# A routed transformer step: earlier clears and logits ahead of the top-k, and a new order of the last expert's second products

## What was changed

1. The table of top-k rows and a small table of constants are cleared ahead of the last sample tile's routing instead of behind its softmax; the cleared columns of `xe` (GpSimd) likewise move to an earlier wait.
2. The first top-k round reads the transposed probabilities in PSUM, where before they were copied to SBUF first.
3. The last sample tile's logits are put before the products of the last conditioning piece (`adaR`, 11), and ScalarE's copy of that piece behind the exponential.
4. The gathered rows' second half (`XS`, 1) is scaled and shifted by ScalarE instead of VectorE, and TensorE waits for it only before the third pair of chunks. The first gather waits for the copy of its slots instead of a later instruction.
5. In the last expert, TensorE does the samples of the first w2 chunk, then takes up all four chunks, does the prompts of all four, then the samples of the other three. The prompt rows' norm, scale and scatter become a chain of their own ahead of the samples' chain.

```diff
--- before.py
+++ after.py
@@ -116,7 +116,7 @@
-    names += [("hT", ST - 1, 0), ("hT", ST - 1, 1), ("adaR", 11), ("logit", ST - 1), ("pS",), ("out", ST, 0), ("out", ST, 1)]
+    names += [("hT", ST - 1, 0), ("hT", ST - 1, 1), ("logit", ST - 1), ("adaR", 11), ("pS",), ("out", ST, 0), ("out", ST, 1)]
@@ -608,10 +613,10 @@
 
             for t in range(ST):
                 save_rows(t)
-            wait_filled(pool, JOB["slotsS",])
+            wait_filled(pool, JOB["o", ST])
             nc.gpsimd.memset(xe[:, :, SLOTS:PADDED], 0.0).then_inc(xe_zeroed, 1)
             pool.wait_ge(xn2_saved, 16 * ST)
-            pool.wait_ge(slots_ready, 1)
+            wait_stored(pool, JOB["slotsS",])
             pool.indirect_dma_start(out=xe_rows[0:CAP_S, :], out_offset=None, in_=xn2_dram[0:SAMPLE, :],
                                     in_offset=bass.IndirectOffsetOnAxis(ap=slot_first_s[0:CAP_S, 0:1], axis=0)).then_inc(gathered, 16)
             save_rows(ST)
@@ -635,14 +640,14 @@
                                     in_offset=bass.IndirectOffsetOnAxis(ap=slot_tok[0:SLOTS, LAST:EXPERTS], axis=0))\
                 .then_inc(last_loaded, 16)
             pool.wait_ge(y_saved, 16 * TILES)
+            pool.wait_ge(last_moved, 1)
+            pool.indirect_dma_start(out=y_prompt.rearrange("b n d -> (b n) d"),
+                                    out_offset=bass.IndirectOffsetOnAxis(ap=slot_out_p[0:CAP_P, LAST:EXPERTS], axis=0),
+                                    in_=last_out_p, in_offset=None).then_inc(last_saved, 16)
             pool.wait_ge(last_scaled, 1)
             pool.indirect_dma_start(out=y_sample.rearrange("b n d -> (b n) d"),
                                     out_offset=bass.IndirectOffsetOnAxis(ap=slot_tok[0:CAP_S, LAST:EXPERTS], axis=0),
                                     in_=last_out[0:CAP_S, :], in_offset=None).then_inc(last_saved, 16)
-            pool.wait_ge(last_moved, 1)
-            pool.indirect_dma_start(out=y_prompt.rearrange("b n d -> (b n) d"),
-                                    out_offset=bass.IndirectOffsetOnAxis(ap=slot_out_p[0:CAP_P, LAST:EXPERTS], axis=0),
-                                    in_=last_out_p, in_offset=None).then_inc(last_saved, 16)
 
 
         @block.tensor
@@ -995,8 +1000,8 @@
                 if t >= 3:
                     route(t - 3)
             route_turn(ST - 1)
+            route(ST - 1)
             ada_product(11)
-            route(ST - 1)
             pe.wait_ge(probs_ready, 1)
             n = JOB["pS",]
             wait_bank_free(pe, n)
@@ -1026,8 +1031,7 @@
                 filled(mm, n)
             route_turn(ST)
             pe.wait_ge(xe_zeroed, 1)
-            for half in range(2):
-                wait_stored(pe, JOB["XS", half])
+            wait_stored(pe, JOB["XS", 0])
 
             def prompt_probs():
                 pe.wait_ge(probs_ready, 2)
@@ -1100,6 +1104,8 @@
                 if first:
                     behind = {(0, 0): lambda: route(ST), (0, 1): prompt_probs, (1, 1): all_slots, (2, 1): prompt_rows}
                     for k2 in range(KT // 2 - 1):
+                        if k2 == 2:
+                            wait_stored(pe, JOB["XS", 1])
                         for which in range(2):
                             w = up_chunk(which, k2)
                             for kt in (2 * k2, 2 * k2 + 1):
@@ -1124,17 +1130,29 @@
                 wait_role_free(pe, "Y_B", expert)
                 for part in range(PARTS - 1):
                     pe.wait_ge(h_turned[part], expert + 1)
-                for i in range(4):
-                    w = down_chunk(i)
-                    if i < 3:
-                        down_sample(i, w)
-                    if i == 0:
-                        pe.wait_ge(h_turned[PARTS - 1], expert + 1)
-                    mm = down_prompt(i, w)
-                    if i < 3:
-                        mm.then_inc(w2_read, 1)
-                role_filled(mm, "Y_B")
-                role_filled(down_sample(3, w), "Y_A")
+                if last:
+                    pieces = [down_chunk(0)]
+                    down_sample(0, pieces[0])
+                    pe.wait_ge(h_turned[PARTS - 1], expert + 1)
+                    pieces += [down_chunk(i) for i in range(1, 4)]
+                    for i in range(4):
+                        mm = down_prompt(i, pieces[i])
+                    role_filled(mm, "Y_B")
+                    for i in range(1, 4):
+                        mm = down_sample(i, pieces[i])
+                    role_filled(mm, "Y_A")
+                else:
+                    for i in range(4):
+                        w = down_chunk(i)
+                        if i < 3:
+                            down_sample(i, w)
+                        if i == 0:
+                            pe.wait_ge(h_turned[PARTS - 1], expert + 1)
+                        mm = down_prompt(i, w)
+                        if i < 3:
+                            mm.then_inc(w2_read, 1)
+                    role_filled(mm, "Y_B")
+                    role_filled(down_sample(3, w), "Y_A")
 
             expert_products(0, first=True)
             with pe.Fori(1, LAST) as expert:
@@ -1351,9 +1369,9 @@
             h2_store(ST - 1)
             scale_rows(ST - 1)
             nc.scalar.activation(stats[:, 157:158], x1_scale[:, 0:1], ACT.Exp)
-            store_ada_rows(11, 12)
             act.wait_ge(max_ready, 1)
             nc.scalar.activation(logits[:, 0:ST], logits[:, 0:ST], ACT.Exp).then_inc(exp_ready, 1)
+            store_ada_rows(11, 12)
             for qd, dst in ((0, gate2_s), (2, gate2_p), (1, gate2_s), (3, gate2_p)):
                 n = JOB["g2", qd]
                 wait_filled(act, n)
@@ -1362,6 +1380,14 @@
                 for rows in strips:
                     ins = nc.scalar.copy(dst[rows], bank(n)[rows])
                 stored(ins, n)
+            act.wait_ge(router_amp_ready, 1)
+            n = JOB["XS", 1]
+            wait_filled(act, n)
+            for j in range(4):
+                kt = 4 + j
+                ins = nc.scalar.activation(xe[:, kt, 0:CAP_S], bank(n)[:, j * CAP_S:(j + 1) * CAP_S], ACT.Identity,
+                                           bias=mod[:, SHIFT2 + kt, 0:1], scale=amp2[:, kt, 0:1])
+            stored(ins, n)
             square(ST)
             h2_store(ST)
             scale_rows(ST)
@@ -1391,15 +1417,21 @@
             act.wait_ge(y_recip, 1)
             nc.scalar.activation(stats[:, 140:140 + TILES], stats[:, 135:135 + TILES], ACT.Sqrt).then_inc(y_rs, 1)
 
+            rows = slice(CAP_S, SLOTS)
+            act.wait_ge(prompt_added, 1)
+            nc.scalar.activation(last_out[rows], last_rows[rows], ACT.Square, accum_out=stats[rows, 150:151]).then_inc(prompt_squared, 1)
+            act.wait_ge(prompt_recip, 1)
+            nc.scalar.activation(stats[rows, 152:153], stats[rows, 151:152], ACT.Sqrt).then_inc(prompt_rs, 1)
+            act.wait_ge(prompt_scaled, 1)
+            nc.scalar.copy(last_out_p, last_out[rows]).then_inc(last_moved, 1)
+            rows = slice(0, CAP_S)
             for half in range(2):
                 act.wait_ge(last_half, half + 1)
-                nc.scalar.activation(last_sq, last_rows[:, half * 512:half * 512 + 512], ACT.Square,
-                                     accum_out=stats[0:SLOTS, 145 + half:146 + half]).then_inc(last_squared, 1)
+                nc.scalar.activation(last_sq[rows], last_rows[rows, half * 512:half * 512 + 512], ACT.Square,
+                                     accum_out=stats[rows, 145 + half:146 + half]).then_inc(last_squared, 1)
                 act.wait_ge(last_squared, half + 1)
             act.wait_ge(last_recip, 1)
-            nc.scalar.activation(stats[0:SLOTS, 148:149], stats[0:SLOTS, 147:148], ACT.Sqrt).then_inc(last_rs, 1)
-            act.wait_ge(last_scaled, 1)
-            nc.scalar.copy(last_out_p, last_out[CAP_S:SLOTS, :]).then_inc(last_moved, 1)
+            nc.scalar.activation(stats[rows, 148:149], stats[rows, 147:148], ACT.Sqrt).then_inc(last_rs, 1)
 
 
         @block.vector
@@ -1707,33 +1739,35 @@
                 nc.vector.tensor_tensor(probs[:, lo:hi, 0:EXPERTS], part, total[:, :, None].to_broadcast([P, n, EXPERTS]), ALU.mult)\
                     .then_inc(probs_ready, 1)
 
-            def top_start(name, work):
-                n = JOB[name,]
-                wait_filled(dve, n)
-                stored(nc.vector.tensor_copy(work, bank(n)[0:EXPERTS, 0:work.shape[1]]), n)
-                wait_stored(dve, n)
-
-            def top_round(work, r):
+            def top_round(work, r, name=None):
 
                 eight = slice(8 * r, 8 * r + 8)
-                link(nc.vector.max(top_val[:, eight], work))
-                nc.vector.max_index(top_at[:, eight], top_val[:, eight], work)
-                link(nc.vector.match_replace(out=work, in_to_replace=top_val[:, eight], in_values=work, imm_value=-1.0))
```

(52 more changed lines are left out.)

## The computation

```python
def rmsnorm(x, w):
    y = x * lax.rsqrt(jnp.mean(x * x, axis=-1, keepdims=True) + EPS)
    return y * w

def ec_moe(x, router_w, w1, w3, w2):          # per token group: N = 512 (sample) or 128 (prompt)
    probs = softmax(xf @ router_w)            # (N, 16)
    cap = 2 * N // 16                         # 64 sample rows, 16 prompt rows for each expert
    gates, idx = lax.top_k(probs.T, cap)
    xe = xf[idx]
    h = silu(einsum('ecd,edf->ecf', xe, w1)) * einsum('ecd,edf->ecf', xe, w3)   # d = 1024, f = 2048
    ye = einsum('ecf,efd->ecd', h, w2) * gates[..., None]
    return zeros.at[idx].add(ye)

def trunk_layer(x, mod, ...):                 # mod: shift, scale and gate rows = silu(c) @ ada_w + ada_b
    x = x + gate1 * (mixed @ w_out)
    h2 = rmsnorm(x, norm2_w) * (1 + scale2) + shift2
    return x + gate2 * ec_moe(h2, ...)

y = rmsnorm(trunk_layer(x, ...), final_norm_w)
```

## Where the time went without the edit

| what | value |
|---|---|
| time, median of 3 runs (lowest to highest) | 1400.8 us (1400.63 to 1402.91) |
| the profiled execution, its time | 1399.78 us |
| the profiled execution, its span | 1398.0 us |
| TensorE busy | 1360.0 us (97%) |
| VectorE busy | 380.0 us (27%) |
| ScalarE busy | 169.1 us (12%) |
| GpSimd busy | 92.9 us (7%) |
| moved by DMA | 470.56 MB, mean 337 GB/s |

### Its profile

The page is one execution under the profiler, slowest core; times in us unless marked ns, Lnnn a source line. Parts: engine busy times, 40 slices in busy tenths (PEclk is TensorE's granted clock), DMA queues, the critical chain, the costliest instruction groups (busy, mean ns, idle before and its releaser), DMA issues.

```text
span 1398.0 us, 24254 instructions
## 1 busy us (share of the span) xinstructions
PE 1360.0 (97%) x10879; PEld 500.5 (36%) x10879; DVE 380.0 (27%) x701; ACT 169.1 (12%) x269; POOL 92.9 (7%) x98
## 2 busy tenths in 40 slices
PE   7999999999899999999999999999999999999995
PEld 3454555655532333333333333333333333333331
DVE  3044154433713031221203022121303212130314
ACT  4343413221210000000000000000000000000011
POOL 0200000000010010100001010000101000000000
PEclk9999999999999999999999999999999999999998
DMA  9533311534739999999999999999999999999993
GB/s 356 185 121 120 128 60 61 188 121 161 282 111 428 417 422 426 419 429 421 428 421 428 421 418 429 420 428 421 428 421 418 430 419 429 420 429 421 422 404 149
DMA packets 57773, 470.56 MB, mean 337 GB/s; under 512 B 5317, under 2 KB 7186, under 8 KB 33162
## 3 DMA queue, kind: packets, MB, share of 16 engines
q1 hardware_dynamic: 50912, 451.51, 77.5%
q0 software_dynamic: 6016, 18.17, 4.3%
q10 hardware_dynamic: 810, 0.37, 0.1%
HBM read 456.66 MB, written 13.37 MB: 336 GB/s over the span
## 4 chain that ended last, share of the span: by engine, by line
PE 94%; DVE 2%; DMA 2%; ACT 1%; issue 1%; SPq 0%; POOLq 0%; POOL 0%; DVEq 0%; ACTq 0%
PE psum L1064 46%; PE psum L1080 15%; PE psum L690 10%; PE psum L1091 8%; PE psum L927 4%; PE psum L742 2%; PE psum L659 2%; DMA ring<-in_exp_w_dram 1%; DMA x<-in_x_prompt_dram 1%; PE psum L680 1%; PE psum L952 1%; PE psum L773 1%; PE psum L852 0%; DVE both L1720 0%; PE psum L865 0%
## 5 line engine op out<-in xcount | busy, mean ns | idle before, releaser
L1064 PE MATMUL psum<-ring,both 128*32 128x512 f32 x6144 | 663.2, 592 | 2.6 <-DMA ring<-in_exp_w_dram 1.4
L1064 PEld LDWEIGHTS psum<-ring,both 128*32 128x32 f32 x6144 | 199.2, 110 | 459.7 <-issue 456.0
L1080 PE MATMUL psum<-ring,both 128*32 128x512 f32 x2048 | 231.4, 592 | 0.0
L1855 DVE TENSOR_TENSOR both<-both,psum 128x512 f32<-128x512 f32 x48 | 50.4, 1050 | 553.7 <-PE psum L1064 553.7
L1378 ACT ACTIVATE both<-psum 128x512 f32<-128x512 f32 x48 | 28.7, 597 | 937.6 <-PE psum L1064 937.6
L690 PE MATMUL psum<-ring,feat 128*128 128x512 f32 x320 | 138.9, 593 | 0.0
L1080 PEld LDWEIGHTS psum<-ring,both 128*32 128x32 f32 x2048 | 66.6, 110 | 153.2 <-issue 153.2
L1091 PE MATMUL psum<-ring,both 128*32 128x512 f32 x1024 | 118.6, 592 | 0.0
L605 POOL DMA_INDIRECT both<-xn_dram,both x45 | 49.5, 1100 | 580.2 <-DVE both L1866 570.8
L690 PEld LDWEIGHTS psum<-ring,feat 128*128 128x128 f32 x320 | 60.2, 190 | 75.2 <-issue 75.0
L1885 DVE SCALAR_TENSOR_TENSOR both<-psum,both 64x512 f32<-64x512 f32 x32 | 24.0, 749 | 180.3 <-PE psum L1091 180.1
(11 more groups left out here) (246 smaller groups left out, 590.1 us busy)
## 6 DMA issues: line engine op xcount, KB each, us to landing
ring<-in_exp_w_dram SPq DMA_DIRECT2D x192, 2048.0 KB, 18.1
ring<-in_ada_w_dram SPq DMA_DIRECT2D x12, 2048.0 KB, 10.9
ring<-in_w_in_dram SPq DMA_DIRECT2D x4, 2048.0 KB, 12.8
ring<-in_w_out_dram SPq DMA_DIRECT2D x2, 2048.0 KB, 9.0
acc_dram<-x POOLq DMA_DIRECT2D x5, 512.0 KB, 2.9
xn_dram<-feat POOLq DMA_DIRECT2D x5, 512.0 KB, 3.5
x<-acc_dram SPq DMA_DIRECT2D x5, 512.0 KB, 17.1
out_dram<-feat SPq DMA_DIRECT2D x5, 512.0 KB, 4.1
```

What stands on the lines that cost most here:

```text
L1064: mm = nc.tensor.matmul(role_bank(role)[f4 * PART:(f4 + 1) * PART, :], xe[:, kt, part * PART:(part + 1) * PART], w[:, kt % 2, f4 * 512:(f4 ...
L1080: mm = nc.tensor.matmul(role_bank("Y_A")[at:at + PART, :], h[:, c, part * PART:(part + 1) * PART], w[:, f, half * 512:(half + 1) * 512], s ...
L1855: role_stored(nc.vector.tensor_tensor(h_rows[:, part, :].rearrange("p (c a) -> p a c", a=PART), silu_h[:, part % 2, :].rearrange("p (a c) ...
```

## Forecast, written ahead of the run

Bounds: a serial chain ahead of the first expert, gapless TensorE between, then TensorE's last products and the last expert's row chain. 7.6 - 2.0 - 1.8 = 3.8 us longer, 1404.6 us; 8 chances in 10 for 1401.8 to 1407.6.

## On the chip

Slower: a run takes 0.58% more time than it did.

The changed kernel takes 1408.99 us (median; 1407.22 to 1411.69), beside 1400.8 us before (1400.63 to 1403.23). The ratio is 1.0058, 95% interval 1.0047 to 1.0068: 8.1 us slower, 6.6 to 9.5. The profiled execution's span is 1407.2 us, before 1398.0.

What follows compares the result with a forecast made beforehand.

Steps and rivals of the forecast that it cites:

- stand of TensorE of 7.6 us: Last expert's second products: TensorE waits for the last w2 chunk, landing at about 1371 us, for up to 7.6 us.
- 2.0 us won at the end: Kernel's end: the add of the prompt rows and the second scatter leave it, about 2.0 us back.
- 1.8 us won at the front: Ahead of the first expert: a shorter serial chain gains 2.6 us at most, estimated 1.8 us, reaching the end whole.
- the clock behind the stand: Last expert, after TensorE's pause: a lower clock would add to the sum; no size given.
- the conditioning piece's 1.92 us: Front: the products of the last conditioning piece leave the serial chain, 1.92 us of the 2.6 us at most.
- the PSUM copy's 0.69 us: Front: the copy out of PSUM goes, 0.69 us of the 2.6 us at most.
- The clears of the tables, moved ahead: Front: nearly hidden already; moved ahead they delay the logits' transposed rows a little; no separate size given.

## Afterwards

### Why the direction was right and the size was not

The forecast was 3.8 us slower, from a stand of TensorE of 7.6 us, less 2.0 us won at the end, less 1.8 us won at the front (everything ahead of and inside the first expert). It came out 8.1 us slower (1400.8 to 1408.99 us), 1.4 us above the top of the range.

**The main cause is the stand for the last w2 chunk, and it was foreseen.** In the last expert the new order takes up all four w2 chunks behind the first chunk's samples. The last of them was issued at 1351.81 us and landed 20.58 us later, at 1372.39, and TensorE stood 7.04 us for it. Before, the same landing time (21.0 us) was hidden, because TensorE came to that chunk last. With the loads of the five tiles of sums, which lie ahead of it in the queue, cut from 2.62 to 0.33 MB and nothing else altered, the wait fell to 1.96 us and the whole loss with it: 1400.26 us, ratio to the kernel before 1.0000. With only the last expert's part of the change the kernel took 1408.7 us, ratio 1.0053. The Trainium skill ("DMA: Bandwidth & Descriptors", section "Two DMAs through the same engine are not ordered") says that descriptors within one queue of a DMA engine start in order; the trace agrees in that the chunk landed 5.1 us sooner when there was less ahead of it, but no run here tells that order from a sharing of the DMA engines' time.

**The step that failed first: the clock behind the stand was named but not counted.** The forecast said that a lower clock after the pause would add to the sum, and put it at nothing. TensorE idled 7 us and came back at a granted clock of 0.50 (1.2 GHz) to about 1378 us; the prompt products took 9.32 us, where at full clock they took 6.86 us with the loads of the sums cut. That is 2.5 us. In that run a stand of 1.96 us left the clock at 1.00. The Trainium skill ("TensorE: Matmul & The Clock Gate", section "Loop structure matters more than you think") warns of matmuls that run cold behind a long wait for a DMA; the products behind the 7.04 us stand agree with it.

**The step that failed second: the 1.8 us at the front did not show.** With the front's part alone the kernel took 1401.36 us, ratio 1.0004 (0.9995 to 1.0014). The forecast took the conditioning piece's 1.92 us and the PSUM copy's 0.69 us as almost all gain. What came in their place:
- The piece did not leave the chain that leads to the top-k. It now stands between the logits and the transposes of the probabilities, where the softmax on VectorE and ScalarE was to hide it, and in all four profiles with this order it took 3.27 to 3.64 us, mostly at half clock (granted 0.50 in the changed kernel), for 1.92 us in the three with the old order. In the changed kernel the transposes started 1.7 us behind the moment when the probabilities were ready (359.60 for 357.90), in the kernel before 0.06 us (357.70 for 357.64).
- The clears of the tables, moved ahead, held up the copy of the transposed rows by 0.5 us (it started 1.68 us behind the start of the rows' transposes for 1.17; the other kernels with the clears ahead agree). With the clears put back behind the softmax the gather was issued 1.4 us sooner than before, but the products behind the prompt rows started only 0.36 us sooner. With the piece put back ahead of the logits it ran at full clock, but the gather came closer behind a weight load and took 5.3 us to land for 3.7. Each of these two is one execution.
- None of these three fronts, the whole one and the two with a part put back, can be told from the kernel before by its time (ratios 1.0004, 1.0002, 1.0002). Stretches at half clock lie at other places from profile to profile, even for the same instructions: with the old front the first chunk took 3.64 us in one execution and 5.34 in another, and with the new front the logits took 3.11 us in one and 2.00 in another, behind the same pause of 1.39 us. For the whole front the interval allows a gain of 0.7 us at most, so the 1.8 us are excluded; how the parts share in what is left is below what these runs resolve, and stays open.

**What was right.** The gain at the end: the prompt rows' chain and scatter left it, and the span ended 14.86 us behind TensorE's last product for 17.44, a gain of 2.6 us (forecast 2.0). The stand was 7.04 us (forecast up to 7.6).

**The sum, as measured:** 7.04 us for the stand, 2.46 us for the clock behind it, less 2.58 us won at the end, make 6.9 us for the last expert (7.4 us, 4.9 to 9.8, by the times of the kernel with that part alone), and the front cost 0.6 us (-0.7 to 2.0). Together that is 7.5 us, against 8.1 us (6.6 to 9.5) measured. Against the forecast of 3.8 us the clock adds 2.5 and the front 2.4 us, and the shorter stand and the larger gain at the end take off 0.6 us each.

### What to carry to other kernels

Before an order is changed so that a weight is used sooner, read the moment when its load lands (issue plus us to landing) and compare it with the new moment of use: a ring that shows no wait in the old order can still have too little slack for the new one. Here the new order asked for all four chunks at about 1365.5 us, and the last of them landed at 1372.4. Count a stand of TensorE as long as the 7 us here twice, once for itself and once for the products behind it at half clock (2.5 us); a stand of 1.96 us, with the clock at 1.00 behind it, cost only itself. And do not read a difference of 2 us in a stage from one profile of each kernel: look at the same stage in a kernel that did not change it.

### What the hardware showed that was not expected

The same instructions ran the first expert chunk in 3.64 us in one execution and in 5.34 us in another, with a granted clock of 1.00 in one and 0.52 in the other. A gather of 64 rows landed in 3.7 us when it was issued 4.8 us behind a 2 MB load, and in 5.3 us when it was issued 2.6 us behind it. In all seven profiles TensorE took its rows up 8.0 to 8.7 us behind the issue of that load. The late landing is one execution, and no run moved the load alone, so that the load is its cause is not shown.
